# First tile of a streaming-encoder layer: a buffer for the last preceding columns, and another order of mixes, Y, stores and row scaling

### Which function is being tuned?

```python
h = rms_norm(x, norm1_g)
u_a, v_a, x_b, g_a, g_b = split(h @ w_in)          # 1024, 1024, 512, 1024, 1024 wide
y_a = gelu(u_a) * (masked_ws @ layer_norm(gelu(v_a)) + b)      # over blocks of 128 rows: the "mixes"
y_b = s5(x_b)                                      # complex diagonal state space: the "states" and "Y"
y_b = gelu(y_b); y_b = y_b * sigmoid(y_b @ w_glu + b_glu)
x = x + (sigmoid(g_a) * (y_a @ w_branch_a) + sigmoid(g_b) * (y_b @ w_branch_b)) @ w_out
h2 = rms_norm(x, norm2_g)
x = x + (silu(h2 @ w_ffn_gate) * (h2 @ w_ffn_up)) @ w_ffn_down
out = rms_norm(x, norm_f_g)
```

### What was edited?

The columns of preceding tile 7 go to the place of the final norm's gain (`gfb`), whose load moves from the early gains to behind the store of these columns; the first v gelu waits for the store of tile 5's columns and no longer for that of tile 7. In the first tile TensorE does two mixes and the last Y ahead of the last gate half, and ScalarE evicts all of Y ahead of that half. SyncE stores the weights glu, mA 0 and mB 0 ahead of Y's round trip; GpSimd casts mB 1 only once Y is back. TensorE waits for the gated rows (`V_yb`) at the first mB and not ahead of the first mA. The rows of tile 1 are scaled one block behind each of the first four merges, and no longer ahead of `gate_out`. The casts of g 0 and g 1 move among the norms.

```diff
-               ("Y", 2), ("f", 5), ("Y", 3), ("sp", 0), ("sp", 1), ("sp", 2), ("sp", 3))
+               ("Y", 2), ("sp", 0), ("sp", 1), ("Y", 3), ("f", 5), ("sp", 2), ("sp", 3))
...
-    XT_prev = [Alloc(arena, vg_off if i in (5, 7) else yb_off).get([4, 512], BF16) for i in range(NTILES)]
+    XT_prev = [Alloc(arena, {5: vg_off, 7: gfb_off}.get(i, yb_off)).get([4, 512], BF16) for i in range(NTILES)]
...  SyncE
-            sync.dma_start(out=gfb, in_=norm_f_g.partition_broadcast(128)).then_inc(L_gb2, 16)
...
         keep("v", 1)
+        sync.wait_ge(*copied(NTILES - 1))
+        sync.dma_start(out=gfb, in_=norm_f_g.partition_broadcast(128)).then_inc(L_gb2, 16)
         keep("f", 1)
         keep("f", 0)
         for h in range(2, 6):
             keep("f", h)
+        keep("glu")
+        keep("mA", 0)
+        keep("mB", 0)
         chunks_back(0)
-        keep("glu")
...
-                if tt != 1 or half == 0:
+                if tt > 1 or tt == 1 and half == 0:
                     take(tt, "mA", half)
-                take(tt, "mB", half)
+                if tt or half:
+                    take(tt, "mB", half)
...  GpSimd
-        cast(0, ("mA", 0), ("mB", 0), ("mA", 1), ("mB", 1), ("wo", 0))
+        cast(0, ("mA", 0), ("mB", 0), ("mA", 1))
+        g.wait_ge(L_yt, 16)
+        cast(0, ("mB", 1), ("wo", 0))
...
             for b in range(4):
+                if (tt, b) == (0, 3):
+                    cast(0, ("g", 0))
                 norm(n_norm2(tt, b))
             if tt == 0:
-                cast(0, ("g", 0), ("u", 0), ("g", 1))
+                cast(0, ("u", 0))
...
                     v_rstd(tt + 1, b)
+                    if (tt, b) == (0, 0):
+                        cast(0, ("g", 1))
...  TensorE
             pe.wait_ge(V_ya, 8 * tt + 8)
-            pe.wait_ge(V_yb, 4 * tt + 4)
...
+                if m == 0:
+                    pe.wait_ge(V_yb, 4 * tt + 4)
...  ScalarE
             if tt == 0 and b == 0:
-                a.wait_ge(*copied(NTILES - 1))
+                a.wait_ge(*copied(5))
...
-                        elif i - 1 > 5:
-                            a.wait_ge(*copied(i - 3))
+                        elif i - 1 == 6:
+                            a.wait_ge(*copied(4))
...
-        for q in range(3):
+        for q in range(4):
             Y_out(0, q)
         f_out(0, 5)
-        Y_out(0, 3)
...  DVE
-        for b in range(4):
-            norm1_scale(1, b)
         gate_out(0)
...
+                if tt == 0 and m < 4:
+                    norm1_scale(1, m)
```

More of the change, by code:

```diff
@@ L159, in build_program @@
     g2b = AL.get([D], F32)
+    gfb_off = AL.off
     gfb = AL.get([D], F32)
```

### What did one profiled run look like?

How to read it: one execution, slowest core, us unless ns; L and a number is a source line. 1 busy time by engine, 2 the same in 40 slices (tenths; PEclk the granted TensorE clock), 3 DMA queues, 4 the chain that set the end, 5 groups by cost and what they waited for, 6 DMA issues and landing times.

```text
span 2080.0 us, 33500 instructions; the slowest of 8 cores (2058.3 to 2080.0 us)
## 1 busy us (share of the span) xinstructions
PE 1920.7 (92%) x10788; PEld 920.6 (44%) x10788; DVE 1129.2 (54%) x2064; ACT 643.5 (31%) x1111; POOL 250.2 (12%) x403
## 2 busy tenths in 40 slices
PE   2597585989999999999999999999999999999998
PEld 1264242434444444444444444444444444444443
DVE  7886777354464627481647355643657173825422
ACT  6583230411323132421432143323241234113211
POOL 6671010100111000100100011000100011000000
PEclk9799798989999999999999999999999999999999
DMA  8979788698679777536653567445654565364333
GB/s 229 207 187 225 201 163 192 122 200 221 226 216 216 201 226 242 162 119 206 203 203 126 178 223 203 146 159 203 202 172 141 191 225 176 110 204 160 139 127 130
DMA packets 123223, 383.89 MB, mean 185 GB/s; under 512 B 42672, under 2 KB 67632, under 8 KB 91696
## 3 DMA queue, kind: packets, MB, share of 16 engines
q1 hardware_dynamic: 107216, 333.77, 48.5%
q0 software_dynamic: 6480, 43.26, 13.4%
q10 hardware_dynamic: 9360, 4.72, 0.9%
HBM read 359.43 MB, written 62.13 MB: 203 GB/s over the span
## 4 chain that ended last, share of the span: by engine, by line
PE 81%; DMA 10%; DVE 3%; issue 2%; ACT 2%; POOL 0%; SPq 0%; DVEq 0%; ACTq 0%; POOLq 0%
PE ps L1024 27%; PE ps L1011 15%; PE ps L1194 14%; PE ps L1154 5%; PE ps L1128 5%; DMA xt_d<-arena 4%; PE ps L940 3%; PE ps L948 3%; PE ps L1135 2%; DMA arena<-w_f 2%; DMA arena<-norm_g 2%; PE ps L1001 1%; DMA arena<-x_prev 1%; DMA w_d<-arena 1%; PE ps L1182 1%
## 5 line engine op out<-in xcount | busy, mean ns | idle before, releaser
L1024 PE MATMUL ps<-arena 128*128 128x512 bf16 (+2 forms) x2848 | 623.5, 379 | 6.3 <-DMA arena<-w_f 3.5
L1024 PEld LDWEIGHTS ps<-arena 128*128 128x128 bf16 x2848 | 275.4, 98 | 329.9 <-issue 14.7
L1011 PE MATMUL ps<-arena 128*128 128x512 bf16 x1536 | 342.8, 382 | 5.7 <-DVE arena L1712 5.3
L1194 PE MATMUL ps<-arena 128*128 128x512 bf16 x1320 | 286.2, 379 | 0.0
L1214 ACT ACTIVATE arena<-arena 128x1024 bf16<-128x1024 f32 (+1 forms) x164 | 169.6, 1034 | 213.8 <-DVE arena L1849 132.9
L1011 PEld LDWEIGHTS ps<-arena 128*128 128x128 bf16 x1536 | 149.2, 98 | 185.0 <-issue 15.2
L1448 ACT ACTIVATE arena<-ps 128x512 f32<-128x512 f32 x176 | 104.2, 597 | 405.1 <-PE ps L1024 372.2
L798 POOL TENSOR_TENSOR arena<-arena 128x1 f32<-128x1 f32 x160 | 52.6, 329 | 1398.0 <-ACT arena L1214 1206.6
L1912 DVE TENSOR_TENSOR arena<-arena,ps 128x512 bf16<-128x512 f32 x176 | 119.6, 686 | 166.8 <-PE ps L1024 152.2
L1194 PEld LDWEIGHTS ps<-arena 128*128 128x128 bf16 x1320 | 128.7, 98 | 154.1
L1921 DVE TENSOR_TENSOR arena<-arena,ps 128x512 f32<-128x512 f32 x64 | 40.0, 683 | 265.0 <-PE ps L1194 260.5
(11 more groups left out here) (149 smaller groups left out, 1972.1 us busy)
## 6 DMA issues: line engine op xcount, KB each, us to landing
arena<-w_d SPq DMA_DIRECT2D x184, 1024.0 KB, 6.3
arena<-w_f POOLq DMA_DIRECT2D x33, 1024.0 KB, 13.1
w_d<-arena SPq DMA_DIRECT2D x24, 1024.0 KB, 11.8
arena<-w_d SPq DMA_DIRECT2D x34, 512.0 KB, 4.9
arena<-x_prev SPq DMA_DIRECT2D x32, 512.0 KB, 11.5
arena<-x_own SPq DMA_DIRECT2D x32, 512.0 KB, 6.6
out<-arena SPq DMA_DIRECT2D x32, 512.0 KB, 2.9
arena<-w_d SPq DMA_DIRECT2D x14, 768.0 KB, 6.0
```

The lines of the kernel that those rows point to most:

```text
L1011: t = pe.matmul(bank(key), w[:, k, i * 128:(i + 1) * 128], hTa[:, k, :], start=(k == 0), stop=(k == 7))
L1024: t = pe.matmul(bank(key)[:, t0:t1], w[:, k, ff * 128:(ff + 1) * 128], hTb[:, k, t0:t1], start=(k == 0), stop=(k == 7))
L1194: t = pe.matmul(bank(("d", tt, h, b)), act[:, f, b * 128:(b + 1) * 128], w[:, fi, :], start=(f == 0), stop=(f == NF - 1))
```

### How fast was the old version?

| | |
|---|---|
| times of the runs, us | 2080.89, 2081.41, 2083.42 |
| median, us | 2081.41 |
| profiled execution: span of its slowest core, us | 2080.0 |
| spans of the 8 cores, us | 2058.3 to 2080.0 |
| TensorE busy | 1920.7 us, 92% of the span |
| DVE busy | 1129.2 us, 54% |
| ScalarE busy | 643.5 us, 31% |
| TensorE busy from 180 to 340 us | 106.2 of 160 us |
| TensorE busy from 340 to 500 us | 144.5 of 160 us |

### What did the forecast say?

Up to about 340 us the first tile was taken to hang on a DVE chain and Y's round trip through memory; 5 + 1 + 4.5 - 1 + 1.7 - 1 + 2 = 12 us gained gave 2069 us, between 2060 and 2078.

### Faster or slower?

The kernel now needs 1.1% less time.

The change makes the kernel 1.1% faster: the ratio to the kernel before is 0.9886, 95% interval 0.9863 to 0.9908, which on 2081.41 us is 23.7 us less, or about 2058 us. Three runs of the kernel after took 2056.69, 2058.06 and 2063.84 us; three more, in which one die had a lower granted clock and which took 2141.95 to 2202.48 us, are left out.

A forecast was written before the change was run, and what follows sets the result against it.

The forecast's parts named there:

- sum of 12 us: Whole kernel: 5 + 1 + 4.5 - 1 + 1.7 - 1 + 2 = 12 us gained, so 2069 us.
- early v gelu: First tile: with its own buffer the first gelu of v starts some 10 us sooner; 5 us gained, perhaps 1 more.
- little waits behind 340 us: Behind about 340 us TensorE hardly waits, so savings or costs ahead of that reach the end almost whole.
- 1 us said for the clock: First tile, early v gelu: perhaps 1 us more gained where TensorE then runs at a higher granted clock.
- The round trip of Y: First tile: Y follows the last states at once, gaining 4.5 us on a round trip that then took 15.60 us.
- 1 us longer by the stores: Round trip of Y: three weight stores ahead in SyncE's queue and one cast behind it, taken as 1 us lost.
- The wait for the gated rows: Ahead of the merges: TensorE's 3.3 us wait shrinks by 1.7 us, since only the second product needs these rows.
- The scalings between the merges: Merges: four row scalings put about 4.3 us on DVE, hidden behind the 4.2 us wait for output weights.
- The later transposes and stores: Behind the row scalings in the merges: transposes and stores start later, counted as 1 us lost.
- The 8.8 us wait for the next columns: Wait for the next tile's columns: may shrink by 2 us, as one weight cast moves away from their store.
- The way to the other side: SyncE blocks on three weights, later on scaled rows; Y and v weights each about 8 us late, ending near 2085 us.

### Why was the prediction right in its direction and wrong in its size?

The main cause of the gain: the first own tile got 20.6 us shorter on the mean of the cores, nearly all of it idle time of TensorE, in two equal parts. One part, 9.7 us, lies between the last states and the first merge (35.7 us before, 26.0 after), where DVE's chain of mixes, row scalings and gated rows had set the pace. The other part is traffic moved out of the way of urgent transfers: 5.6 us in the output projection and 4.0 us in the feed-forward part. The buffer for the preceding columns adds 2.6 us; the longer merges cost 1.3 us. That makes 20.6 us by rounded terms, for 20.5 us of the mean span.

The prediction's sum of 12 us missed in three places. Between the states and the merges it had 5.2 us (4.5 for an earlier Y, 1 lost by the stores, 1.7 for a shorter wait) where 9.7 were gained, and by another path. Behind the first merge it had 1 us (2 gained, 1 lost) where 8.3 were gained; this is the largest miss. For the early v gelu it had 6 us where 2.6 were gained.

Point by point:

- **That little waits behind 340 us and that a gain ahead of it reaches the end.** Right in its second half: tile 1 began 19.7 us sooner and the span ended 20.5 us sooner, both on the mean of the cores. But nearly half of the gain came from waits behind 340 us that the prediction booked with 2 us or as constants.
- **The early v gelu, said to be worth 5 us and 1 more by the clock.** The mechanism is right and the term too large: 2.6 us. The gelu began 8.0 us sooner behind the first scaling, where 10 were said. The 5.27 us of DVE idle were read from the slowest core alone; on six others of before this wait was 0.4 to 4.9 us, and on one there was none. With the columns of tile 7 put back into the place of the v gelu, the stage was 2.5 us longer again, and DVE waited 2.6 us. No run shows the 1 us said for the clock.
- **The round trip of Y, said to be 4.5 us shorter at its start and 1 us longer by the stores.** This step failed, and it is the one with the wrong path: it took Y for what the merges waited for, and that was the DVE chain. In the kernel before, DVE got the mixes 6.0 us behind the states, worked on them for 18 us, then on the four scalings for 4.9 us and on the gated rows for 3, so that these were ready 32.0 us behind the states on the mean; DVE had waited for Y ahead of them 0.3 us on the mean and 1.3 at most. With only the early stores and the cast of mB 1 held back put into the kernel before, Y came back 3.7 us sooner, and the first merge moved by 0.4 us. And moving Y ahead did not bring it back earlier: with the order of Y and mixes alone put back in the kernel after, Y left 4.6 us later and its gelu began at the same time, 14.4 us behind the states. In the kernel after the two have changed places: DVE is done with the mixes 18.1 us behind the states and waits 4.9 us for the gate of Y, so that Y's way now counts; with the cast of mB 1 no longer held back the first merge came 2.5 us later.
- **The wait for the gated rows, said to shrink by 1.7 us.** Right in kind, but the term is too small. TensorE waited 4.5 us for these rows on the mean of the cores before and 1.4 us after. The first merge came 3.6 us behind the gated rows before and 0.1 us after, since the eight matmuls of the first mA now run while DVE still makes these rows. That is 3.5 of the 9.7 us; the other 6.2 us are that the gated rows themselves were ready sooner (25.9 us behind the states instead of 32.0). Before, these eight matmuls took 1.7 us on two cores, 3.0 us on one and 3.4 us on five: TensorE had sat idle for the gelu of Y and then for the gated rows, and on core 1 the granted clock was 0.50, the level of 1.2 GHz, while they ran, against 1.00, or 2.4 GHz, after. No run moved this wait alone.
- **Two ways out of the DVE chain** were in the change at once, the early mixes and the scalings moved away, and each suffices nearly alone, beside the later wait for the gated rows. With the scalings put back the first merge came 27.0 us behind the states, with the order put back 27.8 us, with both as in the change 26.0 us, and in the kernel before with only the early stores and the held cast 35.3 us.
- **The scalings between the merges, said to be hidden behind the wait for the output weights.** Half right. The merges grew by 1.3 us and not by 4.3, but the wait they were to hide behind was gone as well. The other half failed: the prediction kept that wait as a constant, while its end gave most of the 5.6 us in the output projection.
- **The later transposes and stores, booked as 1 us lost.** This step has the wrong sign. In the kernel before, stores of weights already used were in flight beside the cast of the second output weights, which took 15.8 us to land on the mean of the cores and 9.3 after; TensorE waited 1.5 to 4.8 us for it. With three stores early and the cast of mB 1 held back, in the kernel before, the projection fell from 17.8 to 12.7 us; with the scalings put back in the kernel after, so that stores and loads lay beside the cast again, it rose from 12.2 to 16.8 us.
- **The 8.8 us wait for the next columns, said to shrink by 2 us.** The mechanism is right and the term half of what was measured. The wait is gone on all cores and the stage is 4.0 us shorter. With the casts of the gate and up weights alone put back behind the fourth norm, the column store to its load back took 18.6 us instead of 8.0 and the stage 3.7 us more.
- **The way to the other side**, that SyncE blocks ahead of Y: it did not come about. Y was stored 1.6 us behind the states on every core.

The first matmuls of the merges on core 1 (timeline of TensorE), before and then after, and the window in which they run (stretch, us, busy of TensorE, weight load, DVE, ScalarE, GpSimd, granted clock, DMA share, GB/s):

```profile
335.88 3.55 PE L1128 MATMUL ps<-arena 128*128 128x512 bf16 x8 [5.89 <-DVE arena L1778]
```

```profile
336.00:339.00 3.00, 3.00 (x8) 1.03 (x7) 0.00 (x0) 0.00 (x0) 0.00 (x0) 0.50 1.04 205
```

```profile
327.90 1.89 PE L1138 MATMUL ps<-arena 128*128 128x512 bf16 x8
331.19 1.02 PE L1147 MATMUL ps<-arena 128*128 128x512 bf16 x4 [1.40 <-DVE arena L1789]
```

```profile
328.00:330.00 2.00, 1.79 (x9) 0.59 (x6) 1.54 (x3) 1.03 (x2) 0.53 (x1) 1.00 0.52 45
```

The DVE chain of the kernel before, on the same core 1 (timeline of DVE): last mix, four scalings, gated rows, first merge. DVE has no idle time to speak of until the gated rows are done, and TensorE waited 5.9 us for them:

```profile
327.27 0.69 DVE L1837 TENSOR_TENSOR arena<-arena 128x512 bf16<-128x512 bf16 x1 [0.17 <-DVE arena L1834]
327.88 4.87 DVE L1786 SCALAR_TENSOR_TENSOR arena<-arena 128x1024 bf16<-128x1024 f32 x4
332.66 1.29 DVE L1778 SCALAR_TENSOR_TENSOR arena<-arena 128x512 bf16<-128x512 f32 x2
334.23 1.29 DVE L1778 SCALAR_TENSOR_TENSOR arena<-arena 128x512 bf16<-128x512 f32 x2 [0.29 <-ACT arena L1279]
339.61 0.69 DVE L1890 SCALAR_TENSOR_TENSOR arena<-arena,ps 128x512 f32<-128x512 bf16 x1 [4.08 <-PE ps L1128]
```

```profile
PE ps L1001 <- ACT arena L1268: 12.6, 1, 12.6
PE ps L1128 <- DVE arena L1778: 5.9, 1, 5.9
```

The same place in the kernel after, core 1: the last mix, then 5.23 us of idle time ahead of the gated rows.

```profile
322.26 0.69 DVE L1848 TENSOR_TENSOR arena<-arena 128x512 bf16<-128x512 bf16 x1 [0.17 <-DVE arena L1845]
328.18 1.29 DVE L1789 SCALAR_TENSOR_TENSOR arena<-arena 128x512 bf16<-128x512 f32 x2 [5.23 <-PE ps L1012]
```

In the kernel before the long wait for Y stands above the short one for the gated rows, and the short one is what counts: it comes second, so it alone ended the idle time.

What stays open: the mean span explains 20.5 us and the ratio gives 23.7 us. The slowest core gained more than the mean in the profiled runs (23.5 us), as the spans of the cores lie closer together after (12.7 us apart instead of 21.7); no run isolates why. Nor is it settled why tile 1 began 3 us later behind the first silu when the cast of mB 1 was not held back; two cores of that run waited 7.6 and 9.5 us in all for cast weights of the feed-forward part, the cores of the kernel after 3.2 to 5.8.

### What carries over to other kernels?

Where two waits of one engine follow each other, the later one sets the time: to shorten the first, here the 12 to 17 us for Y, brings nothing until the chain behind the second is shorter. A store that frees a slot only later, or a cast that is needed only later, costs as much as a wait if it lies beside a transfer that an engine is waiting for; look at what is in flight at that moment, and not only at the order inside a queue. And read a wait on all cores before putting it into a sum, since the slowest core shows it at its largest.

### What did the runs show of the hardware?

- A store of 512 KB to change the layout took 8.0 us to the load back with two casts of weights issued 5 and 9 us ahead of it on another queue, and 18.6 us with three issued within 5 us ahead. On every core of the kernels before and after and of the run with the casts put back, the store landed 1.0 to 2.6 us after the last cast that was issued ahead of it. The Trainium skill, "DMA: Bandwidth & Descriptors", section "Queues, rings and completion order", says that each DMA engine takes turns between the queues it has work for, a packet at a time. These numbers show that a store is slowed by casts on another queue; no run here tests the turns themselves.
- The way out of Y took 3.8 us when it was issued 6.2 us behind the states and 8.6 us when issued 1.6 us behind them, with the same cast, that of mA 1, issued ahead of it. Either way it had landed 10 us behind the states, and 0.8 to 2.1 us after that cast. Before, the last cast ahead of it was that of mB 1, and Y landed 1.2 to 2.5 us after it. No run moved the cast of mA 1 itself. The two transfers on core 1 of the kernel after (ns of the issue, time of the issue, us to landing), and then with the order put back:

```profile
L827 POOL DMA_DIRECT2D arena<-w_f x1: 527/527/527, 301.9 to 301.9; - x1
...
DMA to landing us min/median/max: 10.8/10.8/10.8
...
L619 SPq DMA_DIRECT2D y_d<-arena x1: 319/319/319, 306.4 to 306.4; - x1
...
DMA to landing us min/median/max: 7.5/7.5/7.5
```

```profile
L827 POOL DMA_DIRECT2D arena<-w_f x1: 530/530/530, 290.2 to 290.2; - x1
...
DMA to landing us min/median/max: 10.7/10.7/10.7
...
L619 SPq DMA_DIRECT2D y_d<-arena x1: 319/319/319, 299.2 to 299.2; - x1
...
DMA to landing us min/median/max: 3.3/3.3/3.3
```

- In the run with the order of Y and mixes put back, core 4 had a granted clock of 0.81 over 40 us while TensorE was busy all the time, between its two levels of 0.5 (1.2 GHz) and 1 (2.4 GHz), and core 1 of the other die 1.00. From 360 to 380 us it was 0.81 on all four cores of that die. The Trainium skill, "TensorE: Matmul & The Clock Gate", section "Part 1: The HAM clock gate", tells of a limiter that takes a whole die to 13/16 of the clock, which is 0.8125. These rows agree with the level, and in this run with the whole die. In three other runs they do not agree with the whole die: with the scalings put back, for one, cores 4 and 5 had 0.81 from 360 to 400 us and cores 6 and 7 of the same die 0.99 to 1.00. There two neighbouring cores had the lower clock by themselves. The windows of core 4 and then of core 1 in the run with the order put back:

```profile
360.00:380.00 20.00, 20.00 (x96) 9.23 (x95) 8.32 (x9) 8.31 (x13) 3.38 (x8) 0.81 0.81 171
380.00:400.00 20.00, 20.00 (x84) 8.62 (x83) 4.26 (x12) 8.46 (x20) 3.34 (x8) 0.81 0.83 172
```

```profile
360.00:380.00 20.00, 20.00 (x106) 9.54 (x105) 3.55 (x9) 9.98 (x22) 2.05 (x5) 1.00 0.86 175
```

The merges took 25 us on the cores of that die and 22.0 us on the others, and that die ended some 12 us later. That is as much as most parts of this change, which is why the stages were compared on cores with the full clock.
